# The last expert pair behind TensorE's branch, and the order of the final norm

## The chip, the cores and the metric

The kernel runs on one core of one Trainium2 chip. The metric is device time in microseconds of one execution. The kernel before takes 719.98 us, the median of three runs (719.41 to 720.37). One further execution was recorded by the hardware profiler; all rows below are from that one. Engines are named as the profile names them: PE is TensorE, DVE VectorE, ACT ScalarE, POOL GpSimd, SP SyncE; a q behind the name (PEq, PEldq) is the engine's sequencer.

## The reference

One layer on 256 tokens of width 1024 in float32: a mixer of windowed attention and a chunked mLSTM, a cross attention on 256 memory tokens, a mixture of experts (32 experts in 4 groups, two experts per token out of the best group), and a final norm. What the change touches is the end:

```python
comb = jnp.sum(jax.nn.one_hot(expert_ids, N_EXPERTS) * gates[..., None], axis=1)
y = jnp.zeros_like(hz)
for e in range(N_EXPERTS):
    he = jax.nn.silu(hz @ w_exp_gate[l, e]) * (hz @ w_exp_up[l, e])
    y = y + comb[:, e:e + 1] * (he @ w_exp_down[l, e])
x = x + y.reshape(B, S, D_MODEL)
...
return rmsnorm(x, norm_final)
```

## The kernel before

Weights are streamed from HBM, 2 MB for each matrix of an expert, three matrices an expert, 192 MB in all. SyncE issues all these transfers in one fixed order, each behind the release of the place in SBUF that it overwrites. Nothing is planned at run time but one branch, told of below.

The 32 experts go in 16 pairs (PAIRS, numbered by G from 0; LAST is 15). Each expert gets its tokens gathered into 32 slots (SLOTS). For a pair, TensorE gathers the tokens, multiplies by the gate and up weights of both experts in one bank of PSUM (gate_up, line 708), turns the result, multiplies by the down weights (down_half, line 766), and adds the pair's rows back to the tokens by a product with a selection matrix (combine, line 744). The sum over all pairs stays in banks 0 to 3: bank 2t + half holds token tile t (128 tokens, two tiles) and half the columns (512 of 1024). ScalarE evacuates what the down product leaves into O before it is combined.

An expert may have more than 32 tokens. The general path then goes over all pairs again, in further blocks of 32 slots. Every engine decides it for itself by `if_general` (lines 504 to 513): it waits for the largest count, loads it into a register and branches over the general body if the count is at most 32. With the inputs used here the general body is not run. In TensorE's program this stands between the combines of pair 14 and the last pair.

The last pair (functions last_down and last_right, line 858) runs its down product column half by column half, since its down weights arrive in six transfers (last_load, line 489): first the left 512 columns of both experts, then the right 512 columns in two parts of the contraction. The left result goes to bank 4, the right one to banks 5 and 6 (256 columns each). ScalarE evacuates banks 4 and 5 (lines 646, 650), VectorE bank 6 (line 1072).

Then the final norm, tile by tile and half by half: ScalarE squares each half with a sum (square, line 642), VectorE multiplies the left half by the gain (left_gained, line 1067) and adds the two sums to a mean (line 1076), GpSimd takes the root (line 1643), ScalarE scales the left half (line 659), VectorE scales and gains the right half (line 1080). SyncE sends three of the four quarters of the output (line 567), ScalarE the fourth (line 661).

Of the kernel before, what the change touches and what calls it, by code (L numbers as in the profile page):

```python
# [12 lines left out]
T = 256  # L13
NT = T // P
# [9 lines left out]
SLOTS = 32  # L24
BLOCKS = T // SLOTS
# [162 lines left out]
def hymba_layer(nc, x, mem, rel_bias_table, w_in, w_out, w_cq, w_ck, w_cv, w_co, w_exp_gate, w_exp_up,  # L188
                w_exp_down, norm_final, vectors, biases, routers, const_tile, const_bands, out):
    jobs, last_of_bank = job_table()  # L190
    with ExitStack() as ctx:
# [3 lines left out]
        def sem(name):  # L195
            return ctx.enter_context(nc.semaphore(name))
# [232 lines left out]
        s_last_down, s_last_o, s_left_y, s_right_y = sem("s_last_down"), sem("s_last_o"), sem("s_left_y"), sem("s_right_y")  # L429
        s_gained, s_outn_act, s_gain_pe, s_gain_sb = sem("s_gained"), sem("s_outn_act"), sem("s_gain_pe"), sem("s_gain_sb")  # L430
# [71 lines left out]

        def if_general(eng, body, next_block=None):

            eng.wait_ge(s_cnt, 1)
            with eng.If(eng.value_load(cmaxi[0:1, 0:1], min_val=0, max_val=T) > SLOTS):
                with eng.Fori(1, BLOCKS) as blk:
                    if next_block is not None:  # L510
                        next_block(blk)
                    with eng.Fori(0, PAIRS) as pair:
                        body(PAIRS * blk + pair, pair, blk)
# [56 lines left out]
        def moe_act(act, lane, evacuate):  # L570
# [75 lines left out]
            nc.scalar.copy(O[:, 0:512], bank[4][:, :]).then_inc(s_last_o, 1)  # L646
            act.wait_ge(s_left_y, 1)
            square(0, 0)
            act.wait_ge(s_last_down, 2)
            nc.scalar.copy(O[:, 512:768], bank[5][:, 0:256]).then_inc(s_last_o, 1)  # L650
            act.wait_ge(s_left_y, 2)
            square(1, 0)
            for t in range(NT):
                act.wait_ge(s_right_y, t + 1)
                square(t, 1)
# [7 lines left out]
        def moe_pe(pe, open_job, close_job, z_transposes, logits):  # L663
# [132 lines left out]
            for G in range(LAST):  # L796
                if G:
                    pe.wait_ge(s_st, G)
                    gate_up(G)
# [53 lines left out]

            if_general(pe, general)

# [5 lines left out]
            w = [arrived(pe, NUMBER[LAST, e, 2], 0) for e in range(2)]  # L861
            for f2 in range(2):
                for e in range(2):
                    for odd in range(2):
                        mm = last_down(bank[4], 0, 512, e, 2 * f2 + odd, w[e])
            mm.then_inc(s_last_down, 1)
            w = [arrived(pe, NUMBER[LAST, e, 2], 1) for e in range(2)]

            def last_right(f2):

                for to, lo in ((bank[5], 0), (bank[6], 256)):
                    for e in range(2):
                        for odd in range(2):
                            mm = last_down(to, lo, 256, e, 2 * f2 + odd, w[e])
                return mm

            last_right(0)
            pe.wait_ge(s_last_o, 1)
            combine(0, 0, ST_last).then_inc(s_left_y, 1)
            for e in range(2):  # L880
                pe.wait_ge(s_we_last[e], 16)
            last_right(1).then_inc(s_last_down, 1)
            combine(1, 0, ST_last).then_inc(s_left_y, 1)
            pe.wait_ge(s_last_o, 3)
            for t in range(NT):
                combine(t, 1, ST_last).then_inc(s_right_y, 1)

        def moe_dve(dve, lane, residual):
# [176 lines left out]
            def left_gained(t):  # L1065
                dve.wait_ge(s_sq, t + 1)
                did(V.tensor_tensor(xn[:, t, 0:512], bank[2 * t][:, :], gain_f[0], ALU.mult), s_gained)

            dve.wait_ge(s_gain_sb, 2)
            left_gained(0)  # L1070
            dve.wait_ge(s_last_down, 2)
            V.tensor_copy(O[:, 768:1024], bank[6][:, 0:256]).then_inc(s_last_o, 1)
            left_gained(1)
            for t in range(NT):
                dve.wait_ge(s_sq, 3 + t)
                did(V.scalar_tensor_tensor(ms[:, 8 + t:9 + t], oms[:, 2 * t:2 * t + 1], EPS, oms[:, 2 * t + 1:2 * t + 2],
                                           ALU.add, ALU.add), s_mean)
            for t in range(NT):
                dve.wait_ge(s_root, 10 + t)
                did(V.scalar_tensor_tensor(xn[:, t, 512:1024], bank[2 * t + 1][:, :], rs[:, 8 + t:9 + t], gain_f[1],  # L1080
                                           ALU.mult, ALU.mult), s_outn)

# [1026 lines left out]
```

## Time and profile before

| what | value |
|---|---|
| median of 3 runs | 719.98 us |
| profiled execution | 720.24 us |
| its span, first to last instruction | 718.5 us |
| PE busy | 589.0 us, 82% of the span |
| DVE, ACT busy | 206.1 us (29%), 89.8 us (12%) |
| mean granted TensorE clock | 0.920 of 2.4 GHz |
| moved by DMA | 239.59 MB, 333 GB/s over the span |
| chain that ended last | PE 56%, DMA 35%, DVE 4%, SPq 3%, issue 1% |

The span is what the trace covers; the profiled execution's time is 1.74 us longer. The last row is the chain of work that ended last, followed back from the last instruction: "issue" in it is time in which an engine waited for nothing that the profile shows.

### The profile page before, as it was taken

The page shows a single profiled execution, that of the slowest core. Times are in us where ns is not written, and L with a number is a line of the kernel's source. Part 1 is how long each engine was busy: PE and PEld are TensorE (multiplying, and loading weights), DVE is VectorE, ACT ScalarE, POOL GpSimd, SP SyncE. Part 2 cuts the span into 40 slices and gives each one's busy share as a digit, 9 for nine tenths or more (in the row PEclk, how much of TensorE's full clock was granted, in tenths as well). Part 3 has the DMA queues.
Part 4 walks back from the last instruction along what each step waited for, and adds up shares of the span by engine and source line. Part 5 has one row for each costly group of instructions (what it writes and reads, how often), then busy time and mean ns, then how long its engine had stood idle before and what let it go on. Part 6 is the DMA issues. An engine that isn't in the chain of part 4 may idle for free.

```text
span 718.5 us, 8819 instructions
## 1 busy us (share of the span) xinstructions
PE 589.0 (82%) x3703; PEld 350.4 (49%) x3703; DVE 206.1 (29%) x513; ACT 89.8 (12%) x200; POOL 7.6 (1%) x19
## 2 busy tenths in 40 slices
PE   6999999989999999996865948659477594785975
PEld 5875568878998575441422414224143241332421
DVE  2367354788643133211202102012010110101101
ACT  2122213101012031100100001000010000100012
POOL 0000000000000000000000000000000000000000
PEclk9999999999999999998979879789797897978998
DMA  9998252400854968999999999999999999999991
GB/s 316 386 373 223 74 184 69 157 30 1 314 224 164 431 244 323 428 427 426 428 430 424 429 427 429 427 427 428 428 425 430 428 424 428 430 428 421 423 368 67
DMA packets 39787, 239.59 MB, mean 333 GB/s; under 512 B 4815, under 2 KB 7236, under 8 KB 26820
## 3 DMA queue, kind: packets, MB, share of 16 engines
q1 hardware_dynamic: 38316, 237.51, 81.2%
q10 hardware_dynamic: 1432, 1.51, 1.0%
q8 instruction: 31, 0.51, 0.3%
q14 instruction: 8, 0.07, 0.0%
HBM read 237.76 MB, written 1.25 MB: 333 GB/s over the span
## 4 chain that ended last, share of the span: by engine, by line
PE 56%; DMA 35%; DVE 4%; SPq 3%; issue 1%; ACT 0%; POOL 0%; POOLq 0%; DVEq 0%; ACTq 0%
DMA ring<-in_w_exp_up_dram 21%; PE bank L708 9%; DMA arena<-in_w_exp_up_dram 9%; PE bank L1330 8%; PE bank L1316 7%; PE bank L1544 5%; PE bank L689 4%; DMA arena<-in_w_exp_down_dram 4%; PE bank L744 4%; PE bank L766 4%; SPq L464 3%; PE bank L1540 3%; PE bank L1304 2%; PE bank L1390 2%; DVE arena L1893 2%
## 5 line engine op out<-in xcount | busy, mean ns | idle before, releaser
L708 PE MATMUL bank<-ring,arena 128*32 128x512 f32 x608 | 138.7, 695 | 52.3 <-DMA arena<-in_w_exp_up_dram 34.9
L708 PE MATMUL bank<-arena 128*32 128x512 f32 x416 | 121.7, 713 | 52.0 <-DMA ring<-in_w_exp_up_dram 37.3
L1002 DVE TENSOR_TENSOR arena<-bank,arena 128x256 f32<-128x256 f32 x32 | 13.6, 425 | 309.1 <-PE bank L689 309.1
L708 PEld LDWEIGHTS bank<-ring,arena 128*32 128x32 f32 x608 | 34.6, 126 | 98.0 <-issue 98.0
L708 PEld LDWEIGHTS bank<-arena 128*32 128x32 f32 x416 | 29.8, 129 | 104.7 <-issue 102.2
L689 PEld LDWEIGHTS bank<-arena 128*128 128x128 f32 x512 | 58.5, 192 | 14.1 <-issue 13.4
L689 PE MATMUL bank<-arena 128*128 128x64 f32 x512 | 61.0, 277 | 0.0
L744 PE MATMUL bank<-arena 128*128 128x512 f32 x128 | 58.1, 595 | 1.3 <-ACT arena L625 1.3
L1316 PE MATMUL bank<-arena,ring 128*128 128x256 f32 x256 | 56.5, 379 | 0.0
L1330 PE MATMUL bank<-ring,arena 128*128 128x512 f32 (+2 forms) x144 | 56.4, 546 | 0.0
L1316 PEld LDWEIGHTS bank<-arena,ring 128*128 128x128 f32 x256 | 48.2, 190 | 7.4 <-issue 1.1
L766 PE MATMUL bank<-arena 128*32 128x512 f32 x256 | 40.2, 595 | 0.0
L766 PE MATMUL bank<-ring,arena 128*32 128x512 f32 x224 | 36.5, 595 | 3.6 <-DMA arena<-in_w_exp_down_dram 2.5
L1330 PEld LDWEIGHTS bank<-ring,arena 128*128 128x128 f32 x144 | 26.0, 190 | 26.9 <-issue 24.9
L600 ACT COPY arena<-bank 128x512 f32<-128x512 f32 x16 | 9.4, 586 | 234.5 <-PE bank L708 234.5
L744 PEld LDWEIGHTS bank<-arena 128*128 128x128 f32 x128 | 22.9, 190 | 25.7 <-issue 24.6
L1544 PE MATMUL bank<-ring,arena 128*128 128x256 f32 x128 | 28.8, 380 | 0.2 <-DVE arena L1933 0.2
L1544 PEld LDWEIGHTS bank<-ring,arena 128*128 128x128 f32 x128 | 24.1, 190 | 3.9 <-issue 0.7
L1544 PE MATMUL bank<-arena 128*128 128x256 f32 x96 | 23.7, 402 | 2.3 <-DVE arena L1937 2.0
L1544 PEld LDWEIGHTS bank<-arena 128*128 128x128 f32 x96 | 19.3, 202 | 5.9 <-issue 3.0
L624 ACT COPY arena<-bank 128x512 f32<-128x512 f32 x15 | 8.8, 586 | 100.1 <-PE bank L766 100.1
L766 PEld LDWEIGHTS bank<-ring,arena 128*32 128x32 f32 x224 | 8.8, 109 | 23.2 <-issue 21.8
(229 smaller groups left out, 534.1 us busy)
## 6 DMA issues: line engine op xcount, KB each, us to landing
ring<-in_w_exp_up_dram SPq DMA_DIRECT2D x17, 2048.0 KB, 38.3
ring<-in_w_exp_gate_dram SPq DMA_DIRECT2D x15, 2048.0 KB, 34.8
arena<-in_w_exp_gate_dram SPq DMA_DIRECT2D x13, 2048.0 KB, 35.0
ring<-in_w_exp_down_dram SPq DMA_DIRECT2D x13, 2048.0 KB, 31.3
arena<-in_w_exp_down_dram SPq DMA_DIRECT2D x13, 2048.0 KB, 29.9
arena<-in_w_exp_up_dram SPq DMA_DIRECT2D x12, 2048.0 KB, 38.2
ring<-in_w_in_dram SPq DMA_DIRECT2D x5, 2048.0 KB, 14.8
arena<-in_w_exp_down_dram SPq DMA_DIRECT2D x7, 1024.0 KB, 24.9
```

Source lines behind the costliest of these rows:

```text
L464: sp.dma_start(dst, expert_rows(2 * pair + e, which, half)).then_inc(s_we[i % N_PLACES][half], 16)
L689: return nc.tensor.matmul(bank[4 + k // 4][:, (k % 4) * 64:(k % 4 + 1) * 64], xn[:, t, k * P:(k + 1) * P], Pg[:, t, :], start=(t == 0) if ...
L708: mm = nc.tensor.matmul(bank[6][32 * j:32 * j + 32, :], xe[:, k, SLOTS * e:SLOTS * (e + 1)], w[j][:, (k % 4) * 512:(k % 4 + 1) * 512], sta ...
L744: return nc.tensor.matmul(bank[2 * t + half][:, :], ST_[:, t * P:(t + 1) * P], O[:, half * 512:(half + 1) * 512], start=False, stop=False, ...
L766: mm = nc.tensor.matmul(bank[4 + half][32 * j:32 * j + 32, :], hE[:, 2 * f2 + odd, e, :], w[e][:, lo:lo + 512], start=(f2 == 0), stop=(f2 ...
L1304: mm = nc.tensor.transpose(b[:, i * n:(i + 1) * n], src, ident)
L1316: mm = nc.tensor.matmul(b[:, c * 256:(c + 1) * 256], w[:, k, c0 + c * 128:c0 + (c + 1) * 128], src[:, k, :], start=(k == 0), stop=(k == KD ...
L1330: mm = nc.tensor.matmul(b[:, 0:cols.stop - cols.start], src[:, k, t * P:(t + 1) * P], w[:, k, cols], start=(k == 0), stop=(k == KD - 1))
L1390: mm = nc.tensor.matmul(b[64 * half:64 * half + 64, c * 256:(c + 1) * 256], w[:, k, h * DA:(h + 1) * DA], hT[:, k, :], start=(k == 0), sto ...
L1540: mm = nc.tensor.matmul(b[:, c * P:(c + 1) * P], W[:, k, c * P:(c + 1) * P], X[:, k, :], start=(fresh and c == 0 and k == 0), stop=(k == 3 ...
L1544: mm = nc.tensor.matmul(b[:, 0:256], X[:, k, :], W[:, k, :], start=(fresh and k == 0), stop=(k == 3), skip_group_check=True)
L1893: did(V.tensor_tensor(out_, a, b_, op), s_sums)
```

## The change

TensorE no longer uses `if_general`. It loads the count into a register ahead of pair 2 and, at the end, tests whether it is at most 32: if so, the last pair follows directly; if not, the general path and behind it a second copy of the last pair. The other engines keep the test where it stood. Within the last pair all down products stand ahead of the four combines, which go tile 0 left, tile 0 right, tile 1 left, tile 1 right. ScalarE squares in that order, VectorE takes its evacuation first and then alternates between the tiles. The left evacuation gets a semaphore of its own.

```diff
--- before.py
+++ after.py
@@ -427,6 +427,7 @@
         s_pos = sem("s_pos")
         s_begun = sem("s_begun")
         s_last_down, s_last_o, s_left_y, s_right_y = sem("s_last_down"), sem("s_last_o"), sem("s_left_y"), sem("s_right_y")
+        s_last_left = sem("s_last_left")
         s_gained, s_outn_act, s_gain_pe, s_gain_sb = sem("s_gained"), sem("s_outn_act"), sem("s_gain_pe"), sem("s_gain_sb")
         s_sq, s_outn = sem("s_sq"), sem("s_outn")
 
@@ -500,17 +501,25 @@
             pe.wait_ge(s_we[place][teller], 16 * count)
             return places[place][:, 2048 * half:2048 * half + 2048]
 
+        def largest_count(eng):
+
+            eng.wait_ge(s_cnt, 1)
+            return eng.value_load(cmaxi[0:1, 0:1], min_val=0, max_val=T)
+
+        def general_blocks(eng, body, next_block=None):
+
+            with eng.Fori(1, BLOCKS) as blk:
+                if next_block is not None:
+                    next_block(blk)
+                with eng.Fori(0, PAIRS) as pair:
+                    body(PAIRS * blk + pair, pair, blk)
+
         def if_general(eng, body, next_block=None):
 
 
 
-            eng.wait_ge(s_cnt, 1)
-            with eng.If(eng.value_load(cmaxi[0:1, 0:1], min_val=0, max_val=T) > SLOTS):
-                with eng.Fori(1, BLOCKS) as blk:
-                    if next_block is not None:
-                        next_block(blk)
-                    with eng.Fori(0, PAIRS) as pair:
-                        body(PAIRS * blk + pair, pair, blk)
+            with eng.If(largest_count(eng) > SLOTS):
+                general_blocks(eng, body, next_block)
 
         def moe_sync(sp):
 
@@ -643,14 +652,12 @@
                                          ACT.Square, scale=D ** -0.5, accum_out=oms[:, 2 * t + half:2 * t + half + 1]), s_sq)
 
             act.wait_ge(s_last_down, 1)
-            nc.scalar.copy(O[:, 0:512], bank[4][:, :]).then_inc(s_last_o, 1)
-            act.wait_ge(s_left_y, 1)
-            square(0, 0)
+            nc.scalar.copy(O[:, 0:512], bank[4][:, :]).then_inc(s_last_left, 1)
             act.wait_ge(s_last_down, 2)
             nc.scalar.copy(O[:, 512:768], bank[5][:, 0:256]).then_inc(s_last_o, 1)
-            act.wait_ge(s_left_y, 2)
-            square(1, 0)
             for t in range(NT):
+                act.wait_ge(s_left_y, t + 1)
+                square(t, 0)
                 act.wait_ge(s_right_y, t + 1)
                 square(t, 1)
             for t in range(NT):
@@ -794,6 +801,9 @@
             gate_up_second(0)
             taken(pe, "cnt", "dve")
             for G in range(LAST):
+                if G == 2:
+
+                    count = largest_count(pe)
                 if G:
                     pe.wait_ge(s_st, G)
                     gate_up(G)
@@ -850,23 +860,12 @@
                 pe.wait_ge(s_o, G)
                 combine_all().then_inc(s_comb, 1)
 
-
-            if_general(pe, general)
-
             def last_down(to, lo, n, e, f, w):
                 j = 2 * e + f % 2
                 return nc.tensor.matmul(to[32 * j:32 * j + 32, 0:n], hE_last[:, f, e, :], w[:, f * 512 + lo:f * 512 + lo + n],
                                         start=(f < 2), stop=(f >= 2))
 
-            w = [arrived(pe, NUMBER[LAST, e, 2], 0) for e in range(2)]
-            for f2 in range(2):
-                for e in range(2):
-                    for odd in range(2):
-                        mm = last_down(bank[4], 0, 512, e, 2 * f2 + odd, w[e])
-            mm.then_inc(s_last_down, 1)
-            w = [arrived(pe, NUMBER[LAST, e, 2], 1) for e in range(2)]
-
-            def last_right(f2):
+            def last_right(f2, w):
 
                 for to, lo in ((bank[5], 0), (bank[6], 256)):
                     for e in range(2):
@@ -874,16 +873,35 @@
                             mm = last_down(to, lo, 256, e, 2 * f2 + odd, w[e])
                 return mm
 
-            last_right(0)
-            pe.wait_ge(s_last_o, 1)
-            combine(0, 0, ST_last).then_inc(s_left_y, 1)
-            for e in range(2):
-                pe.wait_ge(s_we_last[e], 16)
-            last_right(1).then_inc(s_last_down, 1)
-            combine(1, 0, ST_last).then_inc(s_left_y, 1)
-            pe.wait_ge(s_last_o, 3)
-            for t in range(NT):
-                combine(t, 1, ST_last).then_inc(s_right_y, 1)
+            def last_pair():
+
+                w = [arrived(pe, NUMBER[LAST, e, 2], 0) for e in range(2)]
+                for f2 in range(2):
+                    for e in range(2):
+                        for odd in range(2):
+                            mm = last_down(bank[4], 0, 512, e, 2 * f2 + odd, w[e])
+                mm.then_inc(s_last_down, 1)
+                w = [arrived(pe, NUMBER[LAST, e, 2], 1) for e in range(2)]
+
+                last_right(0, w)
+                for e in range(2):
+                    pe.wait_ge(s_we_last[e], 16)
+                last_right(1, w).then_inc(s_last_down, 1)
+
+                pe.wait_ge(s_last_left, 1)
+                combine(0, 0, ST_last).then_inc(s_left_y, 1)
+                pe.wait_ge(s_last_o, 2)
+                combine(0, 1, ST_last).then_inc(s_right_y, 1)
+                combine(1, 0, ST_last).then_inc(s_left_y, 1)
+                combine(1, 1, ST_last).then_inc(s_right_y, 1)
+
+
+
+            with pe.If(count <= SLOTS):
+                last_pair()
+            with pe.Else():
+                general_blocks(pe, general)
+                last_pair()
 
         def moe_dve(dve, lane, residual):
             did, settle = lane.did, lane.settle
@@ -1063,22 +1081,28 @@
             if_general(dve, general, next_block)
 
             def left_gained(t):
-                dve.wait_ge(s_sq, t + 1)
+                dve.wait_ge(s_sq, 2 * t + 1)
                 did(V.tensor_tensor(xn[:, t, 0:512], bank[2 * t][:, :], gain_f[0], ALU.mult), s_gained)
 
-            dve.wait_ge(s_gain_sb, 2)
-            left_gained(0)
-            dve.wait_ge(s_last_down, 2)
-            V.tensor_copy(O[:, 768:1024], bank[6][:, 0:256]).then_inc(s_last_o, 1)
-            left_gained(1)
-            for t in range(NT):
-                dve.wait_ge(s_sq, 3 + t)
+            def last_mean(t):
+                dve.wait_ge(s_sq, 2 * t + 2)
                 did(V.scalar_tensor_tensor(ms[:, 8 + t:9 + t], oms[:, 2 * t:2 * t + 1], EPS, oms[:, 2 * t + 1:2 * t + 2],
                                            ALU.add, ALU.add), s_mean)
-            for t in range(NT):
+
+            def right_out(t):
                 dve.wait_ge(s_root, 10 + t)
                 did(V.scalar_tensor_tensor(xn[:, t, 512:1024], bank[2 * t + 1][:, :], rs[:, 8 + t:9 + t], gain_f[1],
                                            ALU.mult, ALU.mult), s_outn)
+
+            dve.wait_ge(s_last_down, 2)
+            V.tensor_copy(O[:, 768:1024], bank[6][:, 0:256]).then_inc(s_last_o, 1)
+            dve.wait_ge(s_gain_sb, 2)
+            left_gained(0)
+            last_mean(0)
+            left_gained(1)
+            right_out(0)
+            last_mean(1)
+            right_out(1)
 
         block = ctx.enter_context(nc.Block())
 
```

TensorE where the branch stands, before. L744 are the combines of pair 14, L508 is the test, L689 the first product of the general path.

```order
L744 MATMUL bank<-arena 128x512 x3
L508 TENSOR_LOAD cmaxi [waits s_cnt]
L508 ISA x2
L508 COMPARE_AND_BRANCH
L509 UNCONDITIONAL_BRANCH
L512 UNCONDITIONAL_BRANCH
L512 ISA
L689 MATMUL bank<-arena 128x64 [waits s_sg]
L689 MATMUL bank<-arena 128x64 x15
L740 MATMUL bank<-arena 128x128 x2
L838 ISA [waits s_xe]
```

And in the changed program, in the same place. L751 are the combines, L865 the down products of the last pair.

```order
L751 MATMUL bank<-arena 128x512 x3
L900 COMPARE_AND_BRANCH
L865 MATMUL bank<-arena 32x512 [waits s_we7_0,s_we6_0]
L865 MATMUL bank<-arena 32x512 x7
L865 MATMUL bank<-arena 32x256 [waits s_we7_1,s_we6_1]
L865 MATMUL bank<-arena 32x256 x7
L865 MATMUL bank<-arena 32x256 [waits s_we_last1,s_we_last0]
L865 MATMUL bank<-arena 32x256 x7
L751 MATMUL bank<-arena 128x512 [waits s_last_left]
L751 MATMUL bank<-arena 128x512 [waits s_last_o]
```

Behind the test stood the general path, now the last pair; the load of the count has gone from here to the place ahead of pair 2.

The same engine, the last pair before; it is reached over the general path.

```order
L858 MATMUL bank<-arena 32x512 [waits s_we7_0,s_we6_0]
L858 MATMUL bank<-arena 32x512 x7
L858 MATMUL bank<-arena 32x256 [waits s_we7_1,s_we6_1]
L858 MATMUL bank<-arena 32x256 x7
L744 MATMUL bank<-arena 128x512 [waits s_last_o]
L858 MATMUL bank<-arena 32x256 [waits s_we_last1,s_we_last0]
L858 MATMUL bank<-arena 32x256 x7
L744 MATMUL bank<-arena 128x512
L744 MATMUL bank<-arena 128x512 [waits s_last_o]
L744 MATMUL bank<-arena 128x512
L191 UNCONDITIONAL_BRANCH
```

The combine that stood between the two parts of the right half (the first L744 here) now stands behind both, as the rows before these show.

VectorE's end, before: L1067 is the multiplication by the gain, L1072 the evacuation, L1076 the mean, L1080 the right half.

```order
L508 UNCONDITIONAL_BRANCH
L1067 TENSOR_TENSOR arena<-bank,arena 128x512 [waits s_sq,s_gain_sb]
L1072 COPY arena<-bank 128x256 [waits s_last_down]
L1067 TENSOR_TENSOR arena<-bank,arena 128x512 [waits s_sq]
L1076 SCALAR_TENSOR_TENSOR arena<-arena 128x1 [waits s_sq] x2
L1080 SCALAR_TENSOR_TENSOR arena<-bank,arena 128x512 [waits s_root] x2
L191 UNCONDITIONAL_BRANCH
```

And in the changed program, where these are L1085, L1098, L1089 and L1094.

```order
L521 UNCONDITIONAL_BRANCH
L1098 COPY arena<-bank 128x256 [waits s_last_down]
L1085 TENSOR_TENSOR arena<-bank,arena 128x512 [waits s_sq,s_gain_sb]
L1089 SCALAR_TENSOR_TENSOR arena<-arena 128x1 [waits s_sq]
L1085 TENSOR_TENSOR arena<-bank,arena 128x512 [waits s_sq]
L1094 SCALAR_TENSOR_TENSOR arena<-bank,arena 128x512 [waits s_root]
L1089 SCALAR_TENSOR_TENSOR arena<-arena 128x1 [waits s_sq]
L1094 SCALAR_TENSOR_TENSOR arena<-bank,arena 128x512 [waits s_root]
L191 UNCONDITIONAL_BRANCH
```

The evacuation has moved ahead of the gain, and the mean of tile 1 behind the right half of tile 0.

## Rows read from the trace of the kernel before

**Rows 1.** Stretches: us, each engine's busy us (instructions), PEclk, DMA share, GB/s.
```profile
315.00:325.00 10.00, 10.00 (x83) 6.11 (x76) 1.69 (x4) 0.97 (x2) 0.00 (x0) 1.00 1.02 433
700.00:702.00 2.00, 0.00 (x0) 0.00 (x0) 0.00 (x0) 0.00 (x0) 0.00 (x0) 1.00 0.27 97
704.00:706.00 2.00, 2.00 (x16) 0.68 (x12) 0.00 (x0) 0.00 (x0) 0.00 (x0) 0.50 0.00 0
```

**Rows 2.** Chain of waits that ended last, from 690 us: start, us, what.
```profile
696.22 3.67 PE bank L744 x8
699.89 3.35 issue
703.24 4.22 PE bank L858 x32
...
708.52 1.00 PE bank L858 x16
...
711.59 0.70 ACT arena L642 x2
```

**Rows 3.** Line 508, the test: duration ns min/median/max, first and last start us.
```profile
L508 ACTq COMPARE_BRANCH  x1: 58/58/58, 695.8 to 695.8; - x1
L508 PEldq TENSOR_LOAD <-cmaxi x1: 485/485/485, 696.3 to 696.3; - x1
...
L508 PEldq COMPARE_BRANCH  x1: 5912/5912/5912, 697.2 to 697.2; - x1
```

**Rows 4.** DMA queues, 700 to 702 us: packets, MB, share of 16 engines.
```profile
q8 instruction: 1, 0.02, 3.3%
```

**Rows 5.** Line 489, last six weight transfers, in pairs, then the last alone.
```profile
L489 SPq DMA_DIRECT2D arena<-in_w_exp_down_dram x2: 652/4229/7806, 670.7 to 671.4; - x2
...
DMA to landing us min/median/max: 24.9/25.9/26.9
...
L489 SPq DMA_DIRECT2D arena<-in_w_exp_down_dram x2: 1345/5740/10134, 679.3 to 689.4; - x2
...
DMA to landing us min/median/max: 11.4/15.8/20.2
...
L489 SPq DMA_DIRECT2D arena<-in_w_exp_down_dram x1: 1167/1167/1167, 692.1 to 692.1; - x1
...
DMA to landing us min/median/max: 11.4/11.4/11.4
```

**Rows 6.** Timeline of the end: start, us, engine, line, operation [idle before].
```profile
708.45 1.07 PE L858 MATMUL bank<-arena 128*32 128x256 f32 x16
...
709.35 0.69 DVE L1067 TENSOR_TENSOR arena<-bank,arena 128x512 f32<-128x512 f32 x1 [19.19 <-ACT arena L642]
...
709.96 0.41 DVE L1072 COPY arena<-bank 128x256 f32<-128x256 f32 x1
...
712.31 0.16 DVE L1076 SCALAR_TENSOR_TENSOR arena<-arena 128x1 f32<-128x1 f32 x1 [0.28 <-ACT arena L642]
...
712.55 0.55 POOL L1643 TENSOR_TENSOR arena<-arena 128x1 f32<-128x1 f32 x1 [444.51 <-DVE arena L1076]
...
713.19 1.58 ACT L659 ACTIVATE arena<-arena 128x512 f32<-128x512 f32 x2
713.24 1.50 DVE L1080 SCALAR_TENSOR_TENSOR arena<-bank,arena 128x512 f32<-128x512 f32 x2
```

**Rows 7.** Lines 567 (outputs of SyncE) and 191 (TensorE's closing drain).
```profile
L567 SPq DMA_DIRECT2D out_dram<-arena x3: 366/432/450, 713.9 to 714.8; - x3
...
DMA to landing us min/median/max: 2.0/2.3/3.2
...
L191 PEldq DRAIN  x1: 2027/2027/2027, 710.4 to 710.4; - x1
```

**Rows 8.** Timeline of TensorE from pair 2's gate and up products on.
```profile
311.93 7.05 PE L708 MATMUL bank<-ring,arena 128*32 128x512 f32 x64
...
337.00 1.03 PE L708 MATMUL bank<-arena 128*32 128x512 f32 x1 [6.64 <-DMA arena<-in_w_exp_up_dram]
```

## The prediction

> **What bounds the kernel now.** The time to explain is 720.24 us in the profiled execution, whose span is 718.5 us, so 1.74 us lie outside it; the median of the three runs shown, 719.98 us, is 0.26 us less. I read four views, from coarse to fine, and all of them at the end of the program, since nearly everything that is edited stands there.
>
> First the stretches. From pair 2 of the experts on, the 16 DMA engines are full: their share is 1.02 at 433 GB/s in 315 to 325 us [rows 1]. There the stream of weights sets the pace, and TensorE's work counts only where it starves that stream. In 700 to 702 us the stream runs dry at 97 GB/s. What remains after it is a serial tail of small steps, and every us of the tail is a us of the kernel.
>
> Then the chain of waits [rows 2]. TensorE does the combines of pair 14 from 696.22 to 699.89, and then stands for 3.35 us on "issue", a wait for nothing that the profile shows as work. At 703.24 it begins the down products of the last pair.
>
> Third, the line that tests the largest count [rows 3]. TensorE loads the count at 696.3 (485 ns), and the branch behind it is on record for 5912 ns from 697.2, so until 703.1. ScalarE executes the same branch in 58 ns. Both take the usual way, that is both jump over the general path; ScalarE jumps over four operations, TensorE over 74 products. In the same stretch the instruction queue q8 moved one packet while the weights were still coming in [rows 4]. I read the 5.9 us as a jump to code that had to be fetched. It began beside the combines, so 3.35 us of it are bare.
>
> The Trainium skill, Runtime: NRT & Kernel Launch, section Instruction fetch mechanics, says that code is streamed ahead in order in blocks of 16 KiB and that a taken branch to a target outside the two blocks at hand must first fetch the target's block. Rows 3 and 4 agree with it. The same rule speaks against one part of the change, the new jump at its end, weighed under the rivals.
>
> Last, the landings of the last six weight transfers, each the issue time plus the time to landing [rows 5]. The first part lands at 670.7 + 24.9 = 695.6 and 671.4 + 26.9 = 698.3; the second at 679.3 + 20.2 = 699.5 and 689.4 + 11.4 = 700.8; the sixth and last transfer at 692.1 + 11.4 = 703.5. So at 699.9, when TensorE went to stand at the branch, everything for the left half of the last pair was there, and only the last part came as late as the branch ended.
>
> **The change part by part.**
>
> *The branch.* The last pair now follows the test in the program itself, and the general path lies behind it. TensorE's branch is no longer taken in the usual case. No row shows a branch of TensorE that is not taken. The nearest rows are 0.06 us (ScalarE's) below and 5.9 us (TensorE's own, taken) above [rows 3]. I take 0.06, because that row has the same instruction with its target close by, and code that simply follows is closer still. A gain below nothing is excluded for the branch itself. Then the first product starts at 699.9 instead of 703.24. TensorE was busy until then and its granted clock in 700 to 702 was still 1.00 (2.4 GHz); it stood at 0.50 (1.2 GHz) in 704 to 706, after the stall [rows 1]. The chain gives 4.22 us for the left half and the first part of the right at the low clock [rows 2]. At the full one I estimate 2.7 us: 1.7 for the left, where 16 records take 4 steps of 0.43 us (64 such records take 7.05 us at pair 2 [rows 8], a sixteenth of which is 0.44), and 1.0 for the right part, whose like took 1.00 us in the chain [rows 2]. So TensorE is through at 702.6, and now waits for the last transfer.
>
> *What is late next.* The last part lands at 703.5; with 0.1 us to start, the second right part starts at 703.6. It took 1.00 us in the chain until the following product began, so it ends at 704.6. Before, the same part began at 708.45 [rows 6]. The 4.85 us between them are the stall (3.35), the slower clock (1.5) and the combine that stood in between (0.9), less about 1.0 us that TensorE now waits for the landing. The landing is what limits the gain.
>
> *The combines, now all behind the down products.* Four of them in a row took 3.67 us for pair 14 [rows 2], 0.92 each. From 704.6 they end at 705.5, 706.4, 707.4 and 708.3. The second needs both evacuations of the right half. VectorE's copy (0.41 us) stood behind the multiplication by the gain before, from 709.35 to 710.04, and ran at 709.96 [rows 6]. Now it comes first in VectorE's order, so it ends at 705.1, and nobody waits for it. The left evacuation is long over by then.
>
> *The tail, tile by tile.* A square with its readback takes 0.70 us [rows 2]. ScalarE: squares at 705.6, 706.5, 707.5 and 708.4, the last done at 709.1. VectorE: gain of tile 0 (0.69) to 707.1; mean of tile 0 (0.16) to 707.5; its root on GpSimd (0.55) to 708.2; gain of tile 1 from 708.3 to 709.0; right half of tile 0 (0.75 each, two took 1.50) to 709.7 [rows 6]. Here is a new wait: the mean of tile 1 is ready to start at 709.1, but stands behind that right half on VectorE, and starts at 709.7. Those who wait for it are GpSimd's root (709.9 to 710.5), ScalarE's last scaling (0.79, two took 1.58; from 710.6) and VectorE's last right half, both to 711.4. The hand-overs between engines I take at 0.1 us, by the gaps between the same rows. Last output issued: 711.4; before, 714.8 [rows 7].
>
> *The outputs.* The last one took 3.2 us from issue to landing, the earliest of them 2.0, with SyncE's three issued within 0.9 us [rows 7]. Now tile 0 leaves over 1 us earlier, which could shorten the last landing. I keep 3.2 and count up to 1 us for the lower end of the range. So 711.4 + 3.2 + 0.5 to close (as before: 714.8 + 3.2 against 718.5) = 715.1, against 718.5.
>
> *The count, loaded at pair 2 now.* TensorE's queue gets a load of 0.49 us and its checks, until 0.9 us later the branch stood (696.3 to 697.2 [rows 3]). At that place, 311.93 us, TensorE ran without a gap [rows 8]. So up to 0.9 us of shift for pair 2's products, behind which pair 2's releases of the weight places are queued on SyncE. I count nothing, for two reasons with rows: the DMA engines are full over that stretch [rows 1], and TensorE waits 6.64 us for weights at pair 3 [rows 8], where the shift is swallowed. If that cover fails it costs up to 0.9 us.
>
> *The new jump at the end.* TensorE must jump over the general path and its copy of the last pair to reach the end of the block. Bounds: 0.06 and 5.9 us [rows 3]. It is reached about when the last combine is queued; before, TensorE's closing drain began at 710.4 and lasted 2.03 us [rows 7], so 2 us ahead of its last product's end. From 706.3, 5.9 us end at 712.2, before 715.1. I count nothing.
>
> **Sum.** 718.5 - 715.1 = 3.4 us off the span. With the 1.74 us outside it, and taken from the profiled execution, 720.24 - 3.4 = 716.8; against the median of the runs shown, 716.6. The outputs and the last landing are more likely to be shorter than taken than longer (no fetch of code now competes with the weights at 700 us), so I state 716.5. Its own range is 715.2 to 717.8: down by 1 us for the outputs and 0.3 us for a landing sooner, up by 0.9 us of unhidden count load and some tenths in the hand-overs.
>
> **Rivals.**
>
> The stall stays. If TensorE's branch waits for something else than its target's code, the first product stays at 703.24, the second right part starts at 707.46 (703.24 + 4.22), since the landing is over by then, and that is 3.86 us behind the forecast. The last output is issued at 715.3 instead of 714.8, because the mean of tile 1 now stands in a queue. That gives 720.24 + 0.5 = 720.7, and 720.5 against the median: no change that can be told. A measurement of this kernel can tell about 0.2%, 1.4 us. For it speaks that nothing in the trace names what the branch waited for; against it, ScalarE's 58 ns and the packet of rows 4.
>
> The count load at pair 2 is not hidden. Then all later stretches come 0.9 us late, and the time is 717.4. For it speaks that TensorE had no gap there; against it, the full DMA engines.
>
> The new jump holds the end. Its place is TensorE's last instruction before the closing barrier, at which every engine waits. If the jump comes only when the array has drained (708.3), takes two such fetches one after the other (2 x 5.9) and is followed by a drain of 2.0 us, TensorE arrives at 722.1, where the whole span ended at 718.5: 3.6 us more, 723.8 in all. With one fetch it arrives at 716.2 and costs only 1.1 us of the gain. It decides from about 4.8 us of fetch behind a drained array, and makes the kernel slower than before from about 8.2 us. Two packets came for one jump before, but TensorE went on after the first [rows 4]; and the weights that the first one had to share the DMA engines with are gone by 708. The Trainium skill's rule (Runtime: NRT & Kernel Launch, Instruction fetch mechanics) makes this jump a taken one out of reach, so a fetch is due; by the rule alone the sum does not change, as one fetch from 706.3 stays hidden.
>
> **How the numbers follow.** Forecast 0.76, stall stays 0.13, count load 0.06, jump holds the end 0.05. The forecast and the count load are both faster by more than 0.2%, less a little for a forecast that loses most of its gain to hand-overs: 0.81. No change that can be told: 0.14. Slower: 0.05. The range 715.2 to 718.6 takes the forecast's own, the count load and what lies between them and the point where a difference can be told; the stall that stays and the jump, 0.18 together, are left out.
>
> **What would show it.** Right: TensorE's branch of some 0.06 us; the first product of the last pair right behind the combines at about 699.9 with a granted clock of 1.00; then a wait of about 1 us that ends with a DMA landing near 703.5, in place of 3.35 us of issue; last combine near 708.3; mean of tile 1 behind the right half of tile 0 on VectorE; last output near 711.4. Wrong: a branch of several us at 697, or the first product near 703; a closing drain of TensorE later than the outputs' landing; a gap in the DMA engines' share between 312 and 337 us.

## The result, and the profile after

The changed kernel takes 714.68 us (median of 8 runs, 712.06 to 714.91); the kernel before, timed beside it, 719.13 us (8 runs, 716.78 to 720.37, the three behind the forecast's 719.98 among them). The ratio is 0.9937, with a 95% interval of 0.9918 to 0.9956, so about 4.5 us are gone. The forecast was 716.5 us in a range from 715.2 to 718.6: the direction and the mechanism came out, the time lies 0.5 us below the range. The profiled execution of the changed kernel has a span of 712.8 us, 5.7 us less than before.

First the branch, line 900 in the changed program. The rows give duration in ns (min/median/max) and the first and last start in us; the two executions are the test at the end of the combines and the new jump over the general path at the very end.

```profile
L900 PEldq COMPARE_BRANCH  x1: 89/89/89, 694.9 to 694.9; - x1
...
L900 PEldq COMPARE_BRANCH  x1: 1636/1636/1636, 703.8 to 703.8; - x1
```

The test now takes 89 ns, where it took 5912 [rows 3]. The timeline of the end (start, us, engine, line, operation, idle before it and what ended it) shows what follows from it. L751 are the combines, L865 the down products of the last pair, L1089 the mean, L668 the last output.

```profile
694.82 3.67 PE L751 MATMUL bank<-arena 128*128 128x512 f32 x8 [1.28 <-ACT arena L634]
...
698.42 2.79 PE L865 MATMUL bank<-arena 128*32 128x512 f32 x32
...
702.21 1.07 PE L865 MATMUL bank<-arena 128*32 128x256 f32 x16 [1.00 <-DMA arena<-in_w_exp_down_dram]
...
703.21 3.70 PE L751 MATMUL bank<-arena 128*128 128x512 f32 x8
...
707.44 0.19 ACT L651 ACTIVATION_READ_ACCUMULATOR arena<-bank 128x1 f32 x1
...
708.08 0.15 DVE L1089 SCALAR_TENSOR_TENSOR arena<-arena 128x1 f32<-128x1 f32 x1
...
709.70 0.40 ACTq L668 DMA_DIRECT2D out_dram<-arena  x1
```

The first product of the last pair stands directly behind the combines, with no idle time, in place of 3.35 us of issue [rows 2]. The left half and the first right part take 2.79 us in place of 4.22. Then TensorE waits 1.00 us, and what ends that wait is the DMA of the last weights. The chain of waits (start, us, what) agrees: it now goes through that DMA, and the issue time left in it is another one.

```profile
690.68 11.39 DMA arena<-in_w_exp_down_dram
702.08 0.14 issue
702.21 1.07 PE bank L865 x16
703.28 1.93 PE bank L751 x4
...
706.74 1.53 issue
```

The 1.53 us of issue stand between GpSimd's root of tile 0 and its root of tile 1: this is the mean of tile 1 that waits on VectorE behind the gain of tile 1 and the right half of tile 0. Its last square was done at 707.63, it began at 708.08.

In the stretches (columns as in rows 1) the granted clock no longer falls.

```profile
700.00:702.00 2.00, 1.21 (x20) 0.39 (x12) 0.00 (x0) 0.58 (x1) 0.00 (x0) 1.00 0.09 34
702.00:704.00 2.00, 1.79 (x18) 0.98 (x19) 0.42 (x1) 0.37 (x1) 0.00 (x0) 1.00 0.03 8
704.00:706.00 2.00, 2.00 (x6) 0.87 (x6) 0.74 (x2) 1.38 (x4) 0.00 (x0) 1.00 0.00 0
```

It is 1.00 throughout, where 704 to 706 had 0.50 before [rows 1].

Last, the outputs (line 576, time to landing) and TensorE's closing drain.

```profile
L576 SPq DMA_DIRECT2D out_dram<-arena x3: 332/366/432, 708.3 to 709.7; - x3
...
DMA to landing us min/median/max: 2.0/2.2/2.4
...
L191 PEldq DRAIN  x1: 1436/1436/1436, 705.5 to 705.5; - x1
```

SyncE's three outputs leave over 1.4 us and land in at most 2.4, where before they left within 0.9 us and the slowest took 3.2 [rows 7]. ScalarE's single output takes 2.7 us to land, before 3.0. TensorE is through at 706.9, long before them.

Added up, the 5.7 us between the two spans are made of these pieces, each a difference of two times in the two traces:

| stretch | before | after | gained |
|---|---|---|---|
| span's start to pair 0's first gate and up product | 274.88 | 274.32 | 0.56 |
| from there to the issue of the last weights (692.1, 690.7) | 417.2 | 416.4 | 0.8 |
| last weights issued to their products begun (708.45, 702.21) | 16.35 | 11.5 | 4.85 |
| those products to the last output issued (714.80, 709.70) | 6.35 | 7.49 | -1.14 |
| last output issued to the span's end | 3.7 | 3.1 | 0.6 |

The third row is the branch. The fourth is the new order of the end, which costs; the fifth gives half of it back. The first two have no place in the prediction, and the experiments had to say whether they belong to the change.

### The profile page after: what moved, and what is told of

Its sections match the earlier page's. It is cut to its first block, busy times and chain, and to the rows that moved or that the text cites. A ratio compares the mean times of both kernels' runs of the same rounds, so it can differ in the third digit from the quotient of the medians.

```text
span 712.8 us, 8820 instructions
## 1 busy us (share of the span) xinstructions
PE 586.2 (82%) x3703; PEld 349.7 (49%) x3703; DVE 206.0 (29%) x513; ACT 89.6 (13%) x200; POOL 7.6 (1%) x19
## 3 DMA queue, kind: packets, MB, share of 16 engines
HBM read 237.76 MB, written 1.25 MB: 335 GB/s over the span
## 4 chain that ended last, share of the span: by engine, by line
PE 57%; DMA 34%; DVE 4%; SPq 3%; issue 1%; ACT 0%; POOL 0%; POOLq 0%; DVEq 0%; ACTq 0%
DMA arena<-in_w_exp_up_dram 21%; DMA ring<-in_w_exp_up_dram 11%; PE bank L715 11%; PE bank L1354 8%; PE bank L1340 7%; PE bank L1568 5%; PE bank L696 5%; PE bank L773 4%; PE bank L751 4%; PE bank L1564 4%; SPq L490 3%; PE bank L1328 2%; PE bank L1414 2%; DVE arena L1917 2%; DMA arena<-in_w_exp_down_dram 2%; PE bank L1621 1%
## 5 line engine op out<-in xcount | busy, mean ns | idle before, releaser
L751 PE MATMUL bank<-arena 128*128 128x512 f32 x128 | 57.8, 594 | 1.3 <-ACT arena L634 1.3
L751 PEld LDWEIGHTS bank<-arena 128*128 128x128 f32 x128 | 23.1, 190 | 25.5 <-issue 25.2
```

Source lines behind the costliest of these rows:

```text
L751: return nc.tensor.matmul(bank[2 * t + half][:, :], ST_[:, t * P:(t + 1) * P], O[:, half * 512:(half + 1) * 512], start=False, stop=False, ...
```

## Experiments

My theory: the branch that jumps over the general path made TensorE wait until far code had been fetched; all of the gain is this jump, and the new order of the end costs about as much as it saves. The rivals: the new order brings part of the gain; the branch waits for something else than code; the change moved the weight stream.

**The turned branch alone** (e1_branch_alone). The branch and the early count of the changed kernel, with the end of the kernel before:

```diff
+            with pe.If(count <= SLOTS):
+                last_pair()
+            with pe.Else():
+                general_blocks(pe, general)
+                last_pair()
...
                 last_right(0, w)
                 pe.wait_ge(s_last_o, 1)
                 combine(0, 0, ST_last).then_inc(s_left_y, 1)
                 for e in range(2):
                     pe.wait_ge(s_we_last[e], 16)
                 last_right(1, w).then_inc(s_last_down, 1)
                 combine(1, 0, ST_last).then_inc(s_left_y, 1)
```

> Only the turned branch with the early count; the last pair and the final norm keep the order of the kernel before. Theory (the jump to far code was the stall): TensorE's branch under 0.1 us, first down product right behind the combines, a wait of about 1 us for the last weights. The old order puts the first combine into that wait, so I expect the last output 6.1 to 6.3 us after the last weights' products begin, against 7.5 us in the changed kernel: about 1.3 us faster than the changed kernel, near 713.4 us. Rival (the new order of the end brought part of the gain): slower than the changed kernel, 716 us or more.

Measured: 713.75 us (711.67 to 714.59), ratio 0.9936 (0.9912 to 0.9960). The timeline of its end:

```profile
689.81 0.96 PE L774 MATMUL bank<-ring,arena 128*32 128x512 f32 x2 [2.06 <-DMA arena<-in_w_exp_down_dram]
...
690.50 1.13 PE L774 MATMUL bank<-ring,arena 128*32 128x512 f32 x2
...
698.22 2.79 PE L866 MATMUL bank<-arena 128*32 128x512 f32 x32
...
700.94 1.13 PE L752 MATMUL bank<-arena 128*128 128x512 f32 x2
702.00 1.07 PE L866 MATMUL bank<-arena 128*32 128x256 f32 x16
...
708.34 0.40 ACTq L669 DMA_DIRECT2D out_dram<-arena  x1
```

The branch alone brings the whole gain. From the last weights' products (702.00) to ScalarE's output (708.34) it takes 6.34 us, as in the kernel before, and 1.15 us less than in the changed kernel. Two expectations missed. There was no wait for the last weights in this execution: pair 14's second half of down products went at the low clock (1.13 us for what takes 0.62 in the changed kernel's profile), so TensorE came later than the weights. And the 1.3 us ahead of the changed kernel did not show in the time beyond the intervals. In this profile ScalarE's output was not the last to be issued, since one of SyncE's three took 1.29 us to issue:

```profile
L575 SPq DMA_DIRECT2D out_dram<-arena x3: 366/450/1289, 707.5 to 709.2; - x3
```

SyncE's last output therefore left at 709.2 only. From the last weights' products to the end of the span it is 10.6 us, as in the changed kernel (702.21 to 712.8), where the kernel before has 10.0. What held SyncE up was not tried.

**The new end alone** (e2_end_alone). The changed kernel with the branch and the count as before:

```diff
-            with pe.If(count <= SLOTS):
-                last_pair()
-            with pe.Else():
-                general_blocks(pe, general)
-                last_pair()
+            if_general(pe, general)
+            w = [arrived(pe, NUMBER[LAST, e, 2], 0) for e in range(2)]
...
```

> Only the new order of the last pair and of the final norm; TensorE's branch and its count stay where they were. Theory: the 5.9 us branch stays, and the time is that of the kernel before within 0.7 us, rather above it (about 719.3 us), since the four combines now all stand behind the last products. Rival (the order of the end brought part of the gain): 718 us or less.

Measured: 718.24 us (715.81 to 719.72, 12 runs) beside 717.47 for the kernel before (20 runs); ratio 1.0001 (0.9985 to 1.0018). That absolute figure lies between the two expectations, and the kernel before was itself 1.7 us lower beside these runs; the ratio decides, and it is one. Branch and timeline:

```profile
L521 PEldq COMPARE_BRANCH  x1: 6156/6156/6156, 694.2 to 694.2; - x1
```

```profile
700.48 6.49 PE L864 MATMUL bank<-arena 128*32 128x512 f32 x48 [3.60 <-issue]
706.90 3.70 PE L751 MATMUL bank<-arena 128*128 128x512 f32 x8
...
713.39 0.40 ACTq L668 DMA_DIRECT2D out_dram<-arena  x1
```

The stall is back, 3.60 us bare of a branch of 6.16. The order of the end brings nothing on its own, so the rival that it holds part of the gain falls.

**A short general path** (e3_short_body). The kernel before, the same branch taken in the same place, but TensorE's general path cut from 74 products to 13; the products that are left out are not executed for these inputs.

```diff
-                gather_half(0)
-                gather_half(1)
+                gather_one(0, 0)
                 turn_select(bank[7]).then_inc(s_gat, 1)
...
-                gate_up_half(0, half_of(range(4), 0))
-                gate_up_half(1, half_of(range(4), 1)).then_inc(s_gu, 1)
+                nc.tensor.transpose(bank[6][:, 0:P], gu[:, 0:P], ident).then_inc(s_gu, 1)
...
-                down_half(0, half_of((4, 5), 0))
-                down_half(1, half_of((4, 5), 1)).then_inc(s_down, 1)
+                nc.tensor.transpose(bank[4][:, 0:P], gu[:, 0:P], ident).then_inc(s_down, 1)
```

> The kernel before, with TensorE's general path cut to some 12 small products, so that the same taken branch jumps a short way; what is cut is not executed for these inputs. Theory (distance is what costs): branch under 0.2 us, first product right behind the combines, time as with the branch alone, near 713.4 us. Rival (TensorE's taken branch waits for something else): the branch stays near 5.9 us, the stall at 3.3 us, the time at 719 us.

Measured: 712.71 us (711.56 to 714.44, 4 runs), ratio 0.9925 (0.9896 to 0.9954).

```profile
L508 PEldq COMPARE_BRANCH  x1: 365/365/365, 695.9 to 695.9; - x1
```

```profile
698.65 2.79 PE L851 MATMUL bank<-arena 128*32 128x512 f32 x32
...
701.37 1.12 PE L744 MATMUL bank<-arena 128*128 128x512 f32 x2
...
702.76 1.07 PE L851 MATMUL bank<-arena 128*32 128x256 f32 x16 [0.27 <-DMA arena<-in_w_exp_down_dram]
...
709.00 0.40 ACTq L661 DMA_DIRECT2D out_dram<-arena  x1
```

The same test, taken to the same place in the program, costs 0.365 us and leaves no stall, only because the code jumped over is shorter. (Under 0.2 us was expected; the branch is dearer than one not taken, but beside the combines that is hidden.) So the distance of the target is the cause, and the rival that the branch waits for something else falls. That it waits for code agrees with the instruction queue q8. In each of the three profiles with the stall (before, before again, end alone) q8 starts a packet 3.4 to 3.6 us after the branch began and 2.5 to 2.6 us before it ended, and a second one 0.7 us after the end: the two packets that the prediction counts for one jump. In the kernel before, the first is that of [rows 4], at 700.5, and this the second, in 702 to 704 us:

```profile
q8 instruction: 1, 0.02, 4.3%
```

With the short general path the nearest packet of q8 starts 3.4 us after the branch has ended. Here too the first combine (701.37) fills most of the wait for the last weights: 0.27 us of it are left.

**The count loaded late** (e4_late_count). The changed kernel without the load at pair 2:

```diff
-                if G == 2:
-                    count = largest_count(pe)
...
-            with pe.If(count <= SLOTS):
+            with pe.If(largest_count(pe) <= SLOTS):
```

> The changed kernel, with the count loaded right at the branch again. Theory (the load at pair 2 is swallowed by the full DMA engines, and at the branch it is hidden beside 3.7 us of combines): the same as the changed kernel within 0.3 us, 714.7 us. Rival (the early load shifts the weight stream): the last weights land 0.5 us or more at another time, counted from pair 0's gate and up products, and the time moves by as much.

Measured: 713.88 us (712.04 to 715.52, 7 runs), ratio 0.9943 (0.9921 to 0.9966), against 0.9937 for the changed kernel: no difference that these runs can tell. The timeline of TensorE at the place of the load says it more sharply. First the changed kernel, the down products of pair 1 and the gate and up products of pair 2:

```profile
307.91 3.64 PE L773 MATMUL bank<-arena 128*32 128x512 f32 x32
311.37 7.05 PE L715 MATMUL bank<-ring,arena 128*32 128x512 f32 x64
```

And the kernel with the count loaded late:

```profile
306.73 3.64 PE L773 MATMUL bank<-arena 128*32 128x512 f32 x32
310.18 7.05 PE L715 MATMUL bank<-ring,arena 128*32 128x512 f32 x64
```

From the one to the other it is 3.46 us with the load and 3.45 without. The load leaves no gap between the products, so the full DMA engines were not needed as a cover. The last weights are issued 416.9 us behind pair 0, 0.5 us later than in the changed kernel's first profile; that is the step which the rival named, but the changed kernel itself has 417.2 us in its second profile (below), so the place of the load is not shown to move the stream.

**The kernel before once more** (e5_before_again), unchanged, for the two pieces that are open: the front and the weight stream.

> The kernel before once more, for one profile. Theory (1.4 us of the difference between the two first profiles is the front and the weight stream differing from execution to execution): the gate and up products of pair 0 begin anywhere in 271.9 to 274.9 us, the last weights' issue follows 416.4 to 417.2 us later, while the branch (5.9 us) and the 6.35 us from the last weights' products to the last output repeat within 0.2 us. Rival (the change moved the stream): pair 0 begins at 274.9 and the last weights are issued 417.2 us later, as in the first profile.

Measured: 718.11 us, one run. Its branch took 6120 ns. Its first gate and up product of pair 0, and the end:

```profile
273.06 0.62 PE L708 MATMUL bank<-arena 128*32 128x512 f32 x1
```

```profile
700.87 4.48 PE L858 MATMUL bank<-arena 128*32 128x512 f32 x32 [3.51 <-issue]
...
706.33 1.07 PE L858 MATMUL bank<-arena 128*32 128x256 f32 x16
...
712.68 0.40 ACTq L661 DMA_DIRECT2D out_dram<-arena  x1
```

The stall (3.51 us) and the 6.35 us from the last weights' products to the last output repeat to 0.2 us; pair 0 begins 1.8 us sooner than in the first profile of the very same kernel, and the last weights are issued at 689.6, 416.5 us behind it.

**The changed kernel once more** (e6_after_again), unchanged.

> The changed kernel once more, beside the next one on the same chip. Theory: branch 0.09 us, 7.5 us from the last weights' products to the last output, start of pair 0 in the same span of 271.9 to 274.9 us; time about 4.5 us below the kernel before. Rival (the change moved the stream): pair 0 at 274.3 us and the last weights' issue 416.4 us behind it again.

Measured: 714.42 us (712.54 to 715.75, 6 runs), ratio 0.9947 (0.9926 to 0.9968). In the chain of its profile the products of the last pair run through, all 48 records, without a wait for weights:

```profile
690.31 3.56 PE bank L773 x16
...
695.11 3.67 PE bank L751 x8
698.78 3.58 PE bank L865 x48
702.37 1.93 PE bank L751 x4
```

So the 1.00 us wait for the last weights is not there in every execution. The first line shows why: pair 14's second half of down products took 3.56 us, at the low clock as with the branch alone, where it takes 1.96 in the chain of the kernel before. The last weights had landed at 700.7, and TensorE came to them at 701.3. With the late count, where the clock held, the wait was 1.02 us. Pair 0 began at 272.14 us here and the last weights were issued 417.2 us behind it. Over all nine profiles pair 0 begins between 271.93 and 274.88 us, and the last weights follow 416.4 to 417.2 us later:

| profile | pair 0 begins | last weights issued | between |
|---|---|---|---|
| before | 274.88 | 692.1 | 417.2 |
| before, again | 273.06 | 689.6 | 416.5 |
| changed | 274.32 | 690.7 | 416.4 |
| changed, again | 272.14 | 689.3 | 417.2 |
| branch alone | 271.93 | 689.0 | 417.1 |
| end alone | 272.00 | 689.1 | 417.1 |
| short general path | 274.50 | 690.9 | 416.4 |
| late count | 273.13 | 690.0 | 416.9 |
| branch alone, copy first (below) | 274.73 | 691.8 | 417.1 |

From its first to its second profile each kernel, unchanged, moves by as much: pair 0 by 1.8 us before and 2.2 changed, the stream behind it by 0.7 and 0.8. So the 1.4 us in the first two rows of the difference lie within what the execution alone does, and no profile shows the change to have a part in them. What makes the front begin at one time or the other was not tried.

**The branch, the old end, and VectorE's copy first** (e7_branch_copy_first). What the runs up to here suggest as the better version; the diff is against the branch alone:

```diff
-            dve.wait_ge(s_gain_sb, 2)
-            left_gained(0)
             dve.wait_ge(s_last_down, 2)
             V.tensor_copy(O[:, 768:1024], bank[6][:, 0:256]).then_inc(s_last_o, 1)
+            dve.wait_ge(s_gain_sb, 2)
+            left_gained(0)
             left_gained(1)
```

> The turned branch alone (old order of the last pair and of the norm), with VectorE's evacuation of the right result put ahead of the multiplication by the gain. Theory (the old order hides the first combine in the wait for the last weights, and the one good part of the new end is the evacuation): 6.2 us from the last weights' products to the last output, 1.3 us less than the changed kernel, if the first combine does not hold those products up; time 0.5 to 1.3 us below the changed kernel, too little for a clear verdict. Rival (tile by tile is better): as slow as the changed kernel or slower.

Measured: 714.22 us (711.73 to 715.02, 6 runs), ratio 0.9938 (0.9917 to 0.9959).

```profile
699.42 2.79 PE L866 MATMUL bank<-arena 128*32 128x512 f32 x32
...
702.14 1.12 PE L752 MATMUL bank<-arena 128*128 128x512 f32 x2
703.26 1.07 PE L866 MATMUL bank<-arena 128*32 128x256 f32 x16
...
709.50 0.40 ACTq L669 DMA_DIRECT2D out_dram<-arena  x1
```

The last weights land at 691.8 + 11.4 = 703.2, and their products begin at 703.26: the first combine fits the wait exactly. From there to the last output it takes 6.24 us, 1.25 less than in the changed kernel. But from the last output's issue to the span's end it takes 3.7 us (709.50 to 713.2) where the changed kernel takes 3.1; SyncE's outputs leave within 0.9 us again. What is left, some 0.6 us, cannot be told from no difference in these runs; the version is not shown to beat the changed kernel.

## Why the prediction was right and wrong

**The branch: right.** It said 0.06 us in place of 5.9, the first product directly behind the combines, and a clock that stays up; measured 0.089 us, no idle time, 1.00. That it was a jump to far code was only read from the length of the branch and from one packet; the short general path has now shown the distance to be the cause, and the packets of q8 agree that what it waits for is code. The Trainium skill, Runtime: NRT & Kernel Launch, section Instruction fetch mechanics, names the same condition, a taken branch to a target outside the code at hand, and these runs agree: 5.9 to 6.2 us with the long path, 0.365 with the short one.

**What is late next: right where the clock held.** The wait for the last weights was put at about 1 us and came to 1.00, and to 1.02 with the late count. In the second profile of the same kernel it was absent, since the clock fell in pair 14's down products, ahead of the place from which the prediction counted. The gain from the last weights' issue to their products, 4.85 us by the sum, was 4.85 in the table; in that second profile (689.3 to 701.3) it would be about 4.4, so the agreement to the hundredth is luck of the execution.

**The tail tile by tile: right in kind, 0.3 us too dear.** From the last weights' products to the last output it counted 7.8 us (703.6 to 711.4) and measured 7.49; before, 6.35. The mean of tile 1 waited 0.45 us on VectorE, where 0.6 was expected.

**The outputs: the term that was mis-sized inside the sum.** It kept 3.2 us of landing and 0.5 to close, 3.7 in all, and gave the spread of the outputs only to the lower end. Measured 3.1, here and in the three other profiles with the new order of the end (changed again, end alone, late count); the old order has 3.6 to 3.7 in its two profiles of the kernel before, with the short general path and in the last experiment.

**The step that failed: the base and the range.** The sum was taken off one profiled execution, 720.24 us, with the last weights landing at 703.5, and off a median of three runs, 719.98 us, and the range was made of the change's own unknowns alone. But the kernel before takes 716.05 to 720.43 us over the 39 runs shown in three series, so that execution and those three runs stood near the top. The profiled one's front and stream were as late as any of the nine profiles, and 1.4 us later than in the first profile of the changed kernel. Between the forecast, 716.5 us, and the measured 714.68 lie 1.8 us: 0.85 of them are the base (719.98 against 719.13), 0.6 the outputs and 0.3 the tail. The two terms of the sum alone would have left the time inside the range, whose lower end allowed 1 us for the outputs; the base, for which it allowed nothing, carried the time under it. The gain itself comes out: the sum's 3.4 us, the 0.6 us of outputs and the 0.3 us of tail make 4.3 us, close to the 4.5 that the ratio gives; taken off a median of 717.5 to 719.1 us they give 713.2 to 714.8.

**The costs at nothing: right.** The count at pair 2 left no trace. The jump at the end took 1.64 us here, and 3.27 in the second profile, and both ended before the outputs; that rival had its fetch but not its place on the path.

**The rival that the stall stays** is what the end alone shows: with the branch left as it was, the ratio is 1.0001.

## What to carry to other kernels

A rarely used path between two hot pieces of one engine's program is not free because it is skipped: look at the duration of the branch on the sequencer, and if it is microseconds, put the rare path behind the usual one. Before a tail is put into another order, look for a wait that the old order fills: here the first combine stood in the wait for the last weights at no cost. And before a predicted difference is taken off one profile, see where that execution lies among the runs of the same kernel.

## What was not expected of the hardware

The far jump costs very different amounts. While the last weights were still coming in it took 5.9 to 6.2 us in three profiles; at the end of the program, with no weights on the way, 1.64, 3.27, 3.27, 1.96 and 0.42 us in five. The packets of q8 order these eight. The jump ends 2.4 to 2.6 us behind the start of a packet in seven of them, and 0.7 us ahead of the start of the next packet in all eight. What differs is when the first of the two starts: 3.4 to 3.6 us after the jump began in the three long ones, 0.9 us after in those of 3.27, 0.6 to 0.8 us before it in those of 1.64 and 1.96, and 3.4 us before it in that of 0.42. What lets the packet start sooner or later, the load on the DMA engines or the place of the target, was not separated.

TensorE's clock fell in two executions where it held in others after as long an idle time. With the branch alone and in the second profile of the changed kernel, pair 14's down products went at the low clock after 2.06 and 2.07 us of idle time (1.13 us per record from the second step on); in the first profile of the changed kernel they went at the high one after 2.16 us, and with the late count after 2.07. These are the changed kernel's first and second profile, then the late count:

```profile
691.62 0.62 PE L773 MATMUL bank<-ring,arena 128*32 128x512 f32 x2 [2.16 <-DMA arena<-in_w_exp_down_dram]
...
690.31 0.95 PE L773 MATMUL bank<-ring,arena 128*32 128x512 f32 x2 [2.07 <-DMA arena<-in_w_exp_down_dram]
...
690.91 0.62 PE L773 MATMUL bank<-ring,arena 128*32 128x512 f32 x2 [2.07 <-DMA arena<-in_w_exp_down_dram]
```

That costs TensorE 1.6 us (3.57 and 3.56 us for products that took 1.96 in the kernel before's chain), as much as the differences that the experiments were after, and more than the two orders of the end differ by. The wait for the last weights hides part of it: in the second profile of the changed kernel their products began 0.6 us after the landing (700.7 to 701.3), with the branch alone, where the first combine stands ahead of them, 1.7 us (700.3 to 702.00). What made the clock fall stays open.
